# An MLP phase whose LayerNorm epilogue and next front end are moved into the matmul loops

## The edit

`fr_A` to `fr_C` of the next group now run inside the second matmul, one tile per output stripe, on a new buffer `spare` of their own, so `x1` is loaded twice. `ln2_stage` of the group before, and the load of `x1` into the buffer that it frees, now run inside the first matmul, after stripes 1, 3, 5 and 7. The pipeline between groups is gone. Three small staging tiles move to a part of memory that is reused later, which makes room for `spare`.

```diff
+        spare = c2.f32(D)
...
+        def front2_item(g, t):
             setc = 0 if g < 4 else 1
+            row = g * 512 + t * 128
+            return FrontItem(spare, spare_r, setc, 64, 48, (lambda kc, t=t: uT2[:, kc, t * 128:(t + 1) * 128]), r_uT2[t],
+                             load=(lambda row=row: P.dma("sync", spare, x1s[row:row + 128, :], spare_d, writes=[spare_r])))
+
+        def load_x1(g, t):
+            row = g * 512 + t * 128
+            P.dma("sync", xres2[t], x1s[row:row + 128, :], xres2_d[t], writes=[xres2_r[t]])
+
+        def ln2_stage(g, t):
...
+            ln_affine_store(xres2[t], xres2_r[t], dst, xres2_d[t])
+
+        for t in range(4):
+            load_x1(0, t)
+        pipeline([front2_item(0, t) for t in range(4)], [fr_A, fr_B, fr_C])
         for g in range(5):
...
+                if g > 0 and s % 2 == 1 and s // 2 < 4:
+                    t = s // 2
+                    ln2_stage(g - 1, t)
+                    load_x1(g, t)
+            nfi = [front2_item(g + 1, t) for t in range(4)] if g < 4 else None
             for ds in range(4):
                 for kq in range(4):
...
+                    if nfi is not None and kq == 1:
+                        fr_A(nfi[ds])
+                    if nfi is not None and kq == 2:
+                        fr_B(nfi[ds])
+                        fr_C(nfi[ds])
...
-            if g < 4:
-                nf = make_fronts2(g + 1)
-                pipeline([0, 1, 2, 3], [ln2_stage, lambda t: fr_load(nf[t]), lambda t: fr_A(nf[t]),
-                                        lambda t: fr_B(nf[t]), lambda t: fr_C(nf[t])])
-            else:
-                for t in range(4):
-                    ln2_stage(t)
+        for t in range(4):
+            ln2_stage(4, t)
```

More of the change, by code:

```diff
@@ L260, in build_program @@
         eps_t = cvr.f32(8)
-        cv_sb = cvr.f32(128)
-        bm_sb = cvr.f32(128)
-        ps_sb = cvr.f32(128)
+        _stg = Carver(big, 60000)
         mvs = [cvr.f32(8) for _ in range(4)]
@@ L271, in build_program @@
         pers_end = cvr.off
+        _stg = Carver(big, pers_end + 30000)
+        cv_sb = _stg.f32(128)
+        bm_sb = _stg.f32(128)
+        ps_sb = _stg.f32(128)
         R = {}
@@ L938, in build_program @@
         rtmp = [c2.f32(512) for _ in range(2)]
+        spare = c2.f32(D)
+        print('c2.off', c2.off)
         assert c2.off <= NW, c2.off
@@ L949, in build_program @@
         P.dma("sync", tab_b, ln2_b.to_broadcast([128, D]), tab_d2, writes=[res("tab_b")])
-        def make_fronts2(g):
+        spare_r, spare_d = res("spare"), new_dsem()
+        def front2_item(g, t):
             setc = 0 if g < 4 else 1
-            fits = []
-            for t in range(4):
[L955 to L962, removed]
+            row = g * 512 + t * 128
[5 more added lines that the diff above has]
+        def ln2_stage(g, t):
+            row = g * 512 + t * 128
+            dst = ys[row:row + 128, :] if g < 4 else yp[t * 128:(t + 1) * 128, :]
+            ln_affine_store(xres2[t], xres2_r[t], dst, xres2_d[t])
+        for t in range(4):
+            load_x1(0, t)
+        pipeline([front2_item(0, t) for t in range(4)], [fr_A, fr_B, fr_C])
         for g in range(5):
@@ L1005, in build_program @@
                         reads=[PSR[bank], xres2_r[t]], writes=[xres2_r[t]])
[L1006 to L1009, removed]
-            if g < 4:
-                nf = make_fronts2(g + 1)
-                pipeline([0, 1, 2, 3], [ln2_stage, lambda t: fr_load(nf[t]), lambda t: fr_A(nf[t]),
-                                        lambda t: fr_B(nf[t]), lambda t: fr_C(nf[t])])
-            else:
-                for t in range(4):
-                    ln2_stage(t)
-        P.op("pe", lambda e: e.transpose(out=PSB[7][:, 0:8], in_=ps_sb[0:8, :], identity=ident_f[0:8, 0:8]),
+        for t in range(4):
+            ln2_stage(4, t)
+        P.op("pe", lambda e: e.transpose(out=PSB[7][:, 0:8], in_=ident_f[0:8, :], identity=ident_f[0:8, 0:8]),
              reads=[], writes=[PSR[7]], inc=True)
```

## The computation

```python
u2 = (_layer_norm(x1) * (1.0 + scale2) + shift2).astype(dt)
h  = jnp.square(jax.nn.relu(jnp.einsum('btd,df->btf', u2, w_ff1)))   # 2048 -> 8192
f  = jnp.einsum('btf,fd->btd', h, w_ff2)                             # 8192 -> 2048
x2 = (_layer_norm(DEEPNORM_ALPHA * x1 + gate2 * f) * ln2_g + ln2_b).astype(dt)
```

## Where the time went without the edit

| what | value |
|---|---|
| timed runs | 5696.05 and 6017.45 us, median 5856.75 |
| profiled execution, its own time | 5687.13 us |
| span of its slowest core | 5685.6 us |
| TensorE busy | 4212.9 us (74%) |
| VectorE, ScalarE busy | 1266.0 us (22%), 1611.3 us (28%) |
| chain of waits, by engine | TensorE 67%, VectorE 12%, DMA 6%, ScalarE 6% |
| chain of waits, by line | L971 20%, L987 19% |

### Its profile

The page is one execution under the profiler, slowest core; times in us unless marked ns, Lnnn a source line. Parts: engine busy times, 40 slices in busy tenths (PEclk is TensorE's granted clock), DMA queues, the critical chain, the costliest instruction groups (busy, mean ns, idle before and its releaser), DMA issues.

```text
span 5685.6 us, 58444 instructions; the slowest of 8 cores (5655.6 to 5685.6 us)
## 1 busy us (share of the span) xinstructions
PE 4212.9 (74%) x22596; PEld 2113.1 (37%) x22596; DVE 1266.0 (22%) x2351; ACT 1611.3 (28%) x2656; POOL 76.9 (1%) x72
## 2 busy tenths in 40 slices
PE   0223568788787887786465997899599959996996
PEld 0111224343443434433342443344244424443443
DVE  0223531221212212212323202310311041004102
ACT  0222436436355363453222101210211021002101
POOL 1000000000000000000000000000000000000000
PEclk9766779989898999998777998899799979997998
DMA  9999557758668477523444443434334333424342
GB/s 152 163 157 160 122 158 129 163 138 135 181 134 161 131 124 185 129 71 122 144 141 163 155 141 111 170 148 148 133 146 151 133 133 150 148 102 178 148 148 89
DMA packets 208464, 810.00 MB, mean 142 GB/s; under 512 B 8888, under 2 KB 155840, under 8 KB 162240
## 3 DMA queue, kind: packets, MB, share of 16 engines
q1 hardware_dynamic: 70784, 666.14, 32.7%
q0 software_dynamic: 137408, 140.12, 20.7%
HBM read 893.92 MB, written 138.41 MB: 182 GB/s over the span
## 4 chain that ended last, share of the span: by engine, by line
PE 67%; DVE 12%; DMA 6%; ACT 6%; another core or an unknown queue 5%; issue 4%; DVEq 0%; SPq 0%; ACTq 0%; POOLq 0%
PE ps L971 20%; PE ps L987 19%; PE ps L510 6%; PE ps L871 5%; PE ps L840 5%; PE ps L845 5%; PE ps L824 4%; DVE big L446 3%; DVE big L850 2%; DMA big<-w_mod 2%; DVE big L698 1%; ACT big L696 1%; DMA big<-xs 1%; DVE big L700 1%
## 5 line engine op out<-in xcount | busy, mean ns | idle before, releaser
L971 PE MATMUL ps<-big 128*128 128x512 bf16 x5120 | 1117.1, 382 | 19.1 <-ACT big L498 19.1
L987 PE MATMUL ps<-big 128*128 128x512 bf16 x5120 | 1108.3, 379 | 9.3 <-DVE big L979 9.3
L510 PE MATMUL ps<-big 128*128 128x512 bf16 x2368 | 615.1, 425 | 211.3 <-ACT big L744 89.1
L971 PEld LDWEIGHTS ps<-big 128*128 128x128 bf16 x5120 | 503.4, 98 | 631.7 <-issue 35.4
L987 PEld LDWEIGHTS ps<-big 128*128 128x128 bf16 x5120 | 500.6, 98 | 611.1 <-issue 11.6
L834 ACT ACTIVATE big<-ps,big 128x1024 bf16<-128x1024 f32 x584 | 648.1, 1114 | 182.6 <-PE ps L824 182.3
L510 PEld LDWEIGHTS ps<-big 128*128 128x128 bf16 x2368 | 250.7, 108 | 552.8 <-issue 343.3
L977 ACT ACTIVATE big<-ps 128x512 f32<-128x512 f32 x320 | 191.1, 597 | 931.3 <-PE ps L971 931.3
L979 DVE TENSOR_TENSOR big<-big 128x512 bf16<-128x512 f32 x320 | 221.6, 692 | 911.6 <-ACT big L977 911.6
L840 PE MATMUL ps<-big 128*128 128x512 bf16 x1168 | 358.9, 388 | 72.7 <-DVE big L853 72.6
L485 PE MATMUL ps<-big 128*128 128x128 bf16 x896 | 82.6, 265 | 427.4 <-ACT big L476 215.7
(11 more groups left out here) (79 smaller groups left out, 2166.8 us busy)
## 6 DMA issues: line engine op xcount, KB each, us to landing
big<-wsc SPq DMA_DIRECT2D x242, 2048.0 KB, 8.6
wsc<-w_ff POOLq DMA_DIRECT2D x32, 2048.0 KB, 94.9
big<-w_mod POOLq DMA_DIRECT2D x24, 2048.0 KB, 40.1
big<-xs SPq DMA_DIRECT2D x48, 1024.0 KB, 18.3
x1s<-big SPq DMA_DIRECT2D x20, 1024.0 KB, 3.8
big<-x1s SPq DMA_DIRECT2D x20, 1024.0 KB, 5.3
big<-uTs SPq DMA_DIRECT2D x32, 512.0 KB, 17.5
ys<-big SPq DMA_DIRECT2D x16, 1024.0 KB, 3.8
```

Of the source, the lines that this page charges most:

```text
L510: P.op("pe", lambda e, kc=kc: e.matmul(PSB[bank], lhsT=uT[:, slot, kc, :], rhs=sv[:, kc, :], start=(kc == 0), stop=(kc == 15)), reads=[uT_ ...
L971: P.op("pe", lambda e, j=j, kc=kc, sv=sv, bank=bank: e.matmul(PSB[bank], lhsT=sv[:, kc, j * 128:(j + 1) * 128], rhs=uT2[:, kc, :], start=( ...
L987: P.op("pe", lambda e, dc=dc, kc=kc, kq=kq, sv=sv: e.matmul(PSB[4 + dc], lhsT=sv[:, kc, dc * 128:(dc + 1) * 128], rhs=hT[:, kq * 16 + kc, ...
```

## Forecast, written ahead of the run

It took the MLP as bound by TensorE while fed, and by a serial LayerNorm chain between groups. Gain 296 us against stops of 443 to 512, transposes 30 and front end 16: net 193 to 262 on 5687, predicted 5915 us, 5820 to 6020.

## On the chip

Run time went up by 3.5%.

The changed kernel is slower: the ratio of its time to that of the kernel before is 1.0347, with a 95% interval of 1.0331 to 1.0362, near 5892 us against 5693 in the median.

A forecast was written before the change was run, and what follows sets the result against it.

The forecast's parts named there:

- The gain at the four boundaries between groups: Between one group's second matmul and the next group's first: 71.6 us gap and 2.4 us restart saved, 4 x 74 = 296 us.
- slow restarts: First matmul after a group boundary: 224.09 us for 1024 matmuls where four stripes of 256 take 221.7, 2.4 us more.
- A stop: First matmul, after stripes 1, 3, 5, 7: weights queued behind the LN2 store, 25.3 us; sixteen with restarts 443 to 512 us.
- sharing: Sync queue at a stop: the 1 MB load ahead of 2 MB of weights might cost half its 8.6 us more.
- The transposes now inside the second matmul: Transposes moved into the second matmul add at most 16 x 1.87 = 30 us.
- The first front end, through a single buffer: Front end of the first group, now through one buffer: some 16 us more, an estimate, four times 3.9.
- The last two forecast terms: Moved transposes, at most 30 us, and the first front end through one buffer, some 16 us; together 46 us.
- The prediction's other case: Sync queue's waits don't hold back the weights: 5687 - 296 + 46 = 5437 us; chance of faster 0.07.

## Review

### Why the prediction was right

The forecast was slower by 193 to 262 us, 5915 us in all; the measured spans of the slowest core differ by 207.6 us, and the profiled execution took 5894.74 us. The main cause is the one that it named: the sync engine issues its DMAs in order, and the store of an LN2 tile (the second LayerNorm), which waits for the tile's LayerNorm, stands ahead of the loads of the weight slabs for the next two stripes. TensorE ran out of weights 16 times, 425.9 us in all. With these stores, and the `x1` loads that wait for them, on GpSimd's queue and nothing else changed, the waits vanished. On a die at its usual clock the slowest core then took 5435.7 to 5458.5 us, where the kernel before takes 5697.6 and 5699.0; with the stores and loads on the sync queue but three slabs later it took 5427.9 to 5447.4. With two VectorE operations of 2.29 us left out ahead of each store, each wait was 5.1 us shorter.

While the store waits, the sync engine issues nothing: its trace has no DMA between 3528.28 and 3585.60 us, and the DMA share is 0.00 in the 28 us before the first stop, though by the program's order first one and then two of the three slab buffers are free. By the Trainium skill, page DMA: Bandwidth & Descriptors, section Anatomy of one DMA — SWDGE (gpsimd) path, a wait on a semaphore is served by the sequencer that issues the DMA, before dispatch, and not by the DMA engines. The trace of the sync queue agrees with that.

Term by term, from the two traces. First the lines that the terms are read from and that stand nowhere above. The front end of the first group, before, then after (timeline, sync queue and TensorE):

```profile
3016.95 4.01 SPq L151 DMA_DIRECT2D big<-x1s  x4
3032.75 1.86 PE L485 MATMUL ps<-big 128*128 128x128 bf16 x16 [45.63 <-DMA big<-x1s]
3054.55 223.41 PE L971 MATMUL ps<-big 128*128 128x512 bf16 x1024 [3.83 <-ACT big L498]
```

```profile
3014.67 51.22 SPq L151 DMA_DIRECT2D big<-x1s  x8
3043.10 1.87 PE L487 MATMUL ps<-big 128*128 128x128 bf16 x16 [58.08 <-ACT big L478]
3084.45 222.94 PE L983 MATMUL ps<-big 128*128 128x512 bf16 x1024 [3.81 <-ACT big L500]
```

The first matmuls of groups 2 to 4 before (groups are counted from 0), and that of group 2 after, with the sync queue at its first stop:

```profile
4117.41 222.76 PE L971 MATMUL ps<-big 128*128 128x512 bf16 x1024 [3.83 <-ACT big L498]
4647.36 224.01 PE L971 MATMUL ps<-big 128*128 128x512 bf16 x1024 [3.83 <-ACT big L498]
5178.80 222.84 PE L971 MATMUL ps<-big 128*128 128x512 bf16 x1024 [3.82 <-ACT big L498]
```

```profile
4123.90 27.79 PE L983 MATMUL ps<-big 128*128 128x512 bf16 x128
4177.84 30.69 PE L983 MATMUL ps<-big 128*128 128x512 bf16 x128 [26.14 <-DMA big<-wsc]
4234.84 29.50 PE L983 MATMUL ps<-big 128*128 128x512 bf16 x128 [26.32 <-DMA big<-wsc]
4290.53 30.66 PE L983 MATMUL ps<-big 128*128 128x512 bf16 x128 [26.19 <-DMA big<-wsc]
4348.68 113.48 PE L983 MATMUL ps<-big 128*128 128x512 bf16 x512 [27.49 <-DMA big<-wsc]
```

```profile
4164.07 0.34 SPq L151 DMA_DIRECT2D ys<-big  x1
4167.94 0.32 SPq L151 DMA_DIRECT2D big<-x1s  x1
4168.41 0.80 SPq L151 DMA_DIRECT2D big<-wsc  x2
```

- The gain at the four boundaries between groups was put at 296 us, 286 for the gaps and 10 for the slow restarts behind them. The gaps between the second matmul and the next first matmul were 75.83, 75.83, 75.34 and 75.59 us, and are 2.70 each now: 291.8 us. The first matmuls behind them took 893.7 us together, 9.0 more than four times the 221.18 us of one without a stop. Right.
- A stop was put at 25.3 us, or some 30 with the `x1` load ahead in the queue, and 16 of them at 443 to 512 us with their restarts. From the end of the second stripe to the start of the next, the typical one shown above is 12.4 to the store's issue, 3.9 to the load's, 0.5 to the slab's, 9.4 until TensorE starts: 26.2 us. The four groups' first matmuls grew from 893.7 to 1350.1 us together, 456.4 us; against the same work without stop or slow restart that is 465.4 us, 29.1 a stop. Right, at the lower end. The step that was too dear was sharing: the 1 MB load in front of the slab was to cost up to 4.3 us, and cost about 0.6 (the slab landed 9.2 us after its issue in the median of the sixteen stops, where the kernel before has 8.6).
- The transposes now inside the second matmul were put at no more than 30 us. The second matmul of each of four groups grew from 230.00 to 233.35 us, 13.4 us in all. Amid matmuls, at a granted clock of 1.00, a set of 16 takes 1.06 us; in the kernel before, at 0.50 after TensorE had stood idle, it took 1.86.
- The first front end, through a single buffer, was put at 16 us, and cost 32: from the first `x1` load's issue to the first matmul it took 37.6 us and takes 69.8. The estimate counted the loads one after another, which came to some 20 us, but not that four 1 MB loads for `xres2` stand before the first one that the front end needs: its first transposes come 28.4 us after the first load's issue, where it was 15.9, some 12 us more.

Added up: 456.4 - 291.8 + 13.4 + 32.0 - 0.5 (the first group's first matmul) is 209.5 us; the phase ahead of the MLP was 2.1 us shorter on the core traced after. That gives 207.4 of the 207.6. The last two forecast terms came to 46 us where 45.4 was measured, but this agreement is luck: one was some 17 us too high and the other 16 too low.

The prediction's other case, that the queue's waits don't hold back the weights and the gain stands alone with 5437 us, did not come for this kernel. It is what the two kernels measured in which no slab that is needed soon stands behind a waiting store: 5427.9 to 5458.5 us.

### What to carry to other kernels

In this kernel a store that had to wait for a computation held every DMA behind it in the sync engine's list, with the DMA engines idle (share 0.00). When work is moved into a matmul loop, write down the list of each queue in order and ask of every entry that waits what stands behind it and when that is needed; then put the prefetch first, or the store on a queue of its own. By the Trainium skill, page Perfetto Trace Analysis, section DMA Optimizations, it may make sense to issue inputs and outputs from different engines. Here the slabs stayed on one engine, the stores went to another together with the `x1` loads that wait for them, and the kernel took over 430 us less (5893.2 us against 5458.5 at most).

### What the runs showed of the hardware

- A stop of TensorE for weights costs more than its wait: the granted clock was 0.56 in the 28 us of the first stop, and the 128 matmuls after it took 30.72 us where 128 at the full 2.4 GHz take 27.79. The first of them start 0.43 us apart, at a granted clock of 0.50, which is 1.2 GHz.
- Where the 16 stores and 16 loads moved to GpSimd's queue, the sync engine was spared some 11 us of issuing (0.34 us for a store, 0.32 for a load), and the kernel took over 430 us less. The Trainium skill's page DMA: Bandwidth & Descriptors, section Issuing engines are not separate DMA queues, says that DMAs from several engines run on the same 16 DMA engines, and that initiating them on several engines at once saves only the time to initiate them. Taken as a price, that was the 11 us; what the move saved beyond it is the wait in front of the slabs, which the sentence doesn't count.
- A buffer's turn from its store to the load that reuses it (1 MB each) did not take the same time everywhere. From the issue of the one to the issue of the other it took 4.9 to 5.3 us on GpSimd's queue, with slabs moving beside it (DMA share 0.83 to 0.85 in the first five turns), and 3.9 to 4.4 on the sync queue of the changed kernel (0.57 to 0.65 in four). With store and load on the sync queue three slabs later it took 3.9 or 4.0 us in fourteen turns, but 4.7 and 5.1 in two. Whether the queue or the traffic beside it makes the difference is not shown.
